# The first chunk of each feed-forward part in the other four PSUM banks

## Chip, core and metric

One core of a Trainium2 chip runs the whole program. The metric is the device time of one execution in microseconds (us). TensorE multiplies, VectorE and ScalarE read its sums out of PSUM (eight banks of 128 x 512 fp32 values), GpSimd does small norm work, SyncE issues the loads.

## What is computed

Two layers of a decoder trunk over 256 tokens of width 1024, in fp32. Each layer has two feed-forward halves around a token mixer:

```python
for l in range(DEPTH):
    x = x + FFN_HALF * swiglu(rmsnorm(x, ffn1_norm[l]), ffn1_w_gate[l], ffn1_w_up[l], ffn1_w_down[l])
    x = x + token_mixing(rmsnorm(x, mix_norm[l]), ...)
    x = x + FFN_HALF * swiglu(rmsnorm(x, ffn2_norm[l]), ffn2_w_gate[l], ffn2_w_up[l], ffn2_w_down[l])

def swiglu(x, w_gate, w_up, w_down):
    return (jax.nn.silu(x @ w_gate) * (x @ w_up)) @ w_down
```

The hidden width is 2816. So there are four feed-forward parts, two in each layer.

## The kernel before

**Numbers.** Every fp32 operand is split into a high part (rounded to the type fp32r) and a low part (the rest). A product is then high x high, low x high and high x low. ScalarE makes the high part of each weight tile (`high`, line 843), VectorE the low part (`low`, line 1086, semaphore low_ready). Weights come as pairs of 128-row blocks through a ring of six slots.

**A feed-forward part** (`ffn`, line 600) runs over 11 chunks of 256 hidden columns. A chunk has four pairs of the gate and up product (`gate_up_pair`), then two pairs of the down product (`wide_pair`). The gate and up product has four rows of 128 hidden columns, n = 0 to 3, the first two gate, the last two up; each accumulates in a bank of its own, 0 to 3, over eight blocks k of x. For each n and k there is a matmul of 512 columns (line 521: high weights by the high and low part of x) and one of 256 columns (line 525: low weights by the high part). The down product accumulates over all chunks in banks 4 to 7, one for each quarter of x (`quarter`).

**After a chunk's four pairs**, ScalarE copies the second half of the gate banks (line 898) and of the up banks (line 900), VectorE adds the first halves (line 1120, which releases gate_summed; line 1128, up_summed), scales the gate by the row of norm factors (line 1122), ScalarE applies silu (line 905), VectorE multiplies (line 1131), and the result is split (lines 910 and 1137, semaphore hidden_low). The first matmul of the next chunk waits for gate_summed, its row n = 2 for up_summed (lines 547 and 549). From the second chunk on, the down product of the chunk before lies between two chunks' gate and up products on TensorE; the first down product comes after the second chunk's gate and up product.

**The start of a part.** x has to be turned (transposed) into 128 x 128 blocks by TensorE (`turn_group`, line 503), in two groups of four blocks. The first group is turned just before the last quarter of the product ahead (`last_pairs`), the second after the first pair of weights. ScalarE and VectorE read the turned blocks out (lines 863 and 1104; semaphores blocks_high and blocks_low). Feed-forward parts turn into banks 4 to 7. Each quarter of the product ahead is added to x by VectorE (`residual`, line 1114, semaphore residual_done), in VectorE's order: quarters 0 to 2, low parts of the first group, quarter 3, low parts of the second group (`add_and_turn`). The first pair is multiplied with high parts alone first, and waits for the low parts (`low_wait`) in its middle. The norm factors are turned into a row in bank 4 (`turn_row`, line 590) between the third and the fourth pair, and ScalarE copies the row out (`copy_row`, line 893) ahead of line 898.

The very first part (layer 0) has no product ahead: x is loaded, and nothing is added. "Turned" in the code marks the other three.

Of the kernel before, what the change touches and what calls it, by code (L numbers as in the profile page):

```python
# [49 lines left out]
DH = 64  # L50
DEPTH = 2
# [30 lines left out]
GAIN_ROWS = (3 * KB + 1) * DEPTH  # L82
# [61 lines left out]
def build(nc, a):  # L144
    ctx = ExitStack()
    with ctx:
# [72 lines left out]
            return gates[:, half, c0 + n * S:c0 + (n + count) * S]  # L219

        BANKS_BEFORE = {ST_FFN1: 0, ST_MIX: 4, ST_O: 8, ST_MERGED: 10, ST_FFN2: 14}
        GROUP_BANKS = {ST_FFN1: (4, 5, 6, 7), ST_MIX: (2, 3, 2, 3), ST_O: (6, 7, 6, 7), ST_MERGED: (2, 3, 2, 3), ST_FFN2: (4, 5, 6, 7)}

        def hT(tile, buf):

            return tile[:, 2 * buf:2 * buf + 2]

        QUARTERS = [(0, 0), (1, 0), (0, 1), (1, 1)]

        def quarter(half, cols):  # L230
            return bank[4 + half + 2 * cols]
# [25 lines left out]
        def value(name, layer, k):  # L257

            return layer * PER_LAYER[name] + (k + CREDIT.get(name, 0))
# [225 lines left out]
        def _(pe):  # L485
# [20 lines left out]
                    if n % 2:  # L506
                        last.then_inc(sem["blocks_turned"], 1)

            def gate_up_pair(layer, p, j, chunk=0, i_pairs=0, release=0, low_wait=None):

                pe.wait_ge(sem["low_ready"], value("low_ready", layer, i_pairs + p + 1))
                slot = PAIR_SLOT[p]
                pair = (2 * j, 2 * j + 1)

                def column(k, n):

                    return slice((k % 2) * 512 + n * P, (k % 2) * 512 + n * P + P)

                def full(k, n):

                    return nc.tensor.matmul(bank[n][:, :], w_high[:, slot, column(k, n)], xT[:, k], start=k == 0, stop=False)  # L521

                def high_part(k, n, weights=w_low, start=False):

                    return nc.tensor.matmul(bank[n][:, 0:S], weights[:, slot, column(k, n)], xT_high[:, k], start=start, stop=k == KB - 1)  # L525

                def low_part(k, n):

                    return nc.tensor.matmul(bank[n][:, S:2 * S], w_high[:, slot, column(k, n)], xT_low[:, k], start=False, stop=False)

                if low_wait:
                    for n in range(4):
                        one = high_part(0, n, w_high, True)
                        if n == 0 and release:
                            one.then_inc(sem["pair_used"], release)
                    for k in pair:
                        for n in range(4):
                            high_part(k, n)
                    low_wait()
                    for n in range(4):  # L540
                        low_part(0, n)
                    for n in range(4):
                        last = full(1, n)
                else:
                    for n in range(4):
                        if j == 0 and n == 0:
                            pe.wait_ge(sem["gate_summed"], value("gate_summed", layer, chunk - 1))
                        if j == 0 and n == 2:
                            pe.wait_ge(sem["up_summed"], value("up_summed", layer, chunk - 1))
                        for k in pair:  # L550
                            one = full(k, n)
                            if n == 0 and k == pair[0] and release:
                                one.then_inc(sem["pair_used"], release)
# [32 lines left out]
            def turn_row(layer, n):  # L586

                pe.wait_ge(sem["norm_ready"], value("norm_ready", layer, n))
                for half in range(HALVES):
                    last = nc.tensor.transpose(bank[4][:, half * P:half * P + P], norm_scale[:, half:half + 1].to_broadcast([P, P]),  # L590
                                               ident[:, :])
                last.then_inc(sem["row_turned"], 1)

# [6 lines left out]
            def ffn(layer, first, stage, turned, chunks_before, after):  # L600
# [9 lines left out]

                    pe.wait_ge(sem["blocks_low"], value("blocks_low", layer, banks_split(stage, 0, 0)))

                gate_up_pair(layer, first, 0, release=2 if turned else 0, low_wait=first_low)

                if turned:
                    pe.wait_ge(sem["residual_done"], value("residual_done", layer, 0 if stage == ST_FFN1 else 8))
                else:
                    pe.wait_ge(x_loaded[1], 16 * HALVES)
                pe.wait_ge(sem["blocks_low"], value("blocks_low", layer, banks_split(stage, 0, 1)))
                turn_group(layer, stage, 1, x)  # L620
                gate_up_pair(layer, first + 1, 1)
                pe.wait_ge(sem["blocks_low"], value("blocks_low", layer, banks_split(stage, 1, 0)))
                gate_up_pair(layer, first + 2, 2)
                turn_row(layer, 3 if chunks_before else 1)
                pe.wait_ge(sem["blocks_low"], value("blocks_low", layer, banks_split(stage, 1, 1)))
                gate_up_pair(layer, first + 3, 3)
# [136 lines left out]
            def branches(layer):  # L763
# [34 lines left out]
                def turn_residual():  # L798
# [11 lines left out]
            nc.tensor.transpose(bank[0][:, 0:GAIN_ROWS], gain_rows[0:GAIN_ROWS, :], ident[0:GAIN_ROWS, 0:GAIN_ROWS]  # L810
                                ).then_inc(gains_turned, 1)
            for layer in range(DEPTH):
                def turn_for_mixing():
# [16 lines left out]
        def _(act):  # L830
# [59 lines left out]
            def copy_row(layer, n):  # L890

                act.wait_ge(sem["row_turned"], value("row_turned", layer, n))
                act.activation(norm_row[:, :], bank[4][:, 0:S], ACT.Copy).then_inc(sem["row_ready"], 1)

            def copy_rest(layer, chunk):

                act.wait_ge(sem["gate_done"], value("gate_done", layer, chunk))
                act.activation(gate_scaled[:, :, :], banks[:, 0:2, S:2 * S], ACT.Copy).then_inc(sem["rest_copied"], 1)  # L898
                act.wait_ge(sem["gate_up_done"], value("gate_up_done", layer, chunk))
                act.activation(up_sum[:, :, :], banks[:, 2:4, S:2 * S], ACT.Copy).then_inc(sem["rest_copied"], 1)  # L900

            def silu_gate(layer, chunk):

# [152 lines left out]

            act.wait_ge(gains_turned, 1)
            for i, g in enumerate((G_FFN1, G_MIX, G_FFN2)):
                act.activation(gains_all[:, :, g:g + KB], bank[0][:, 16 * i:16 * i + 16].rearrange("p (l k) -> p l k", l=DEPTH), ACT.Copy)
            for l in range(DEPTH):  # L1060
                act.activation(gains_all[:, l, G_SUBLN:G_SUBLN + 1], bank[0][:, 48 + l:49 + l], ACT.Copy, scale=1.0 - LAM_INIT[l])
            act.drain().then_inc(gains_ready, 1)

            act.wait_ge(constants_ready, 1)
# [15 lines left out]
        def _(dve):  # L1080
# [36 lines left out]
            def scale_gate(layer, chunk):  # L1117

                dve.wait_ge(sem["rest_copied"], value("rest_copied", layer, 2 * chunk - 1))
                dve.tensor_tensor(gate_scaled[:, :, :], banks[:, 0:2, 0:S], gate_scaled[:, :, :], ALU.add).then_inc(sem["gate_summed"], 1)  # L1120
                dve.drain()
                dve.tensor_tensor(gate_scaled[:, :, :], gate_scaled[:, :, :], norm_row[:, :].unsqueeze(1).to_broadcast([P, 2, S]), ALU.mult  # L1122
                                  ).then_inc(sem["gate_scaled"], 1)

            def multiply_hidden(layer, chunk):

                dve.wait_ge(sem["rest_copied"], value("rest_copied", layer, 2 * chunk))
                dve.tensor_tensor(up_sum[:, :, :], banks[:, 2:4, 0:S], up_sum[:, :, :], ALU.add).then_inc(sem["up_summed"], 1)
# [321 lines left out]
```

## Time and profile before

| | |
|---|---|
| median of 3 runs | 1161.25 us (1161.24 to 1161.34) |
| the profiled execution | 1161.08 us |
| its span, first to last instruction | 1159.3 us |
| TensorE busy | 1148.8 us |
| VectorE busy | 779.6 us |
| ScalarE busy | 639.9 us |
| granted TensorE clock, mean of the core | 1.000 |

The busy time of TensorE counts from a matmul's start to its modelled end; matmuls overlap, so what one costs is read from the distance of two starts. The rows are in microseconds from the span's start. PE is TensorE, DVE is VectorE, ACT is ScalarE.

### The profile page before, as it was taken

Reading aid. Unit: us, or ns where it says so; the run is one execution under the profiler, and the core shown is the slowest. Engines: PE = TensorE matmul, PEld = TensorE weight load, DVE = VectorE, ACT = ScalarE, POOL = GpSimd, SP = SyncE. Lnnn points to the kernel's source line nnn. Section 1 sums busy time; section 2 is a strip of 40 time slices with the busy share of each in tenths; the row PEclk is TensorE's granted clock in tenths of the full one; section 3 lists DMA queues with packets and bytes.
Section 4 is the critical chain, followed back from the end, with each engine's and each line's share of the span. In section 5 each row is a group of like instructions: output and inputs, shape, how many; then the busy total and the mean of one; then the engine's idle time right before and its main releaser. Section 6 shows DMA issues by size and latency. Waiting matters only on the chain.

```text
span 1159.3 us, 16118 instructions
## 1 busy us (share of the span) xinstructions
PE 1148.8 (99%) x5963; PEld 961.0 (83%) x5963; DVE 779.6 (67%) x1072; ACT 639.9 (55%) x936; POOL 72.1 (6%) x81
## 2 busy tenths in 40 slices
PE   8999999999999999999999999999999999999998
PEld 6888888888778888888888888888887888888887
DVE  4766657778857676566677656668687495766655
ACT  6545545657773565455555544556576745555542
POOL 3200000221100000000040000002110000000000
PEclk9999999999999999999999999999999999999999
DMA  9955554454534665556567555536445545656520
GB/s 312 287 192 197 188 185 146 161 167 146 171 136 166 218 218 182 183 184 193 175 156 240 188 182 184 188 103 216 146 153 174 180 142 188 218 186 194 190 84 37
DMA packets 138364, 207.34 MB, mean 179 GB/s; under 512 B 6818, under 2 KB 99028, under 8 KB 138292
## 3 DMA queue, kind: packets, MB, share of 16 engines
q1 hardware_dynamic: 137444, 205.55, 53.8%
q0 software_dynamic: 752, 0.79, 0.8%
q8 instruction: 47, 0.77, 0.3%
q14 instruction: 25, 0.20, 0.1%
q10 hardware_dynamic: 96, 0.02, 0.0%
HBM read 205.29 MB, written 1.05 MB: 178 GB/s over the span
## 4 chain that ended last, share of the span: by engine, by line
PE 96%; ACT 1%; DVE 1%; DMA 1%; issue 0%; SPq 0%; ACTq 0%; DVEq 0%
PE bank L521 27%; PE bank L489 17%; PE bank L493 16%; PE bank L492 16%; PE bank L525 14%; PE bank L503 1%; DMA raw<-in_ffn_w_up 1%; PE bank L705 1%; PE bank L675 1%; PE bank L691 1%; PE bank L690 1%; PE bank L722 1%; DVE probs L1258 0%; DVE oT_low L1097 0%; ACT w_high L843 0%
## 5 line engine op out<-in xcount | busy, mean ns | idle before, releaser
L1086 DVE TENSOR_TENSOR w_low<-raw,w_high 128x1024 fp32r<-128x1024 f32 x388 | 470.7, 1231 | 299.8 <-ACT w_high L843 299.2
L843 ACT ACTIVATE w_high<-raw 128x1024 fp32r<-128x1024 f32 x388 | 403.9, 1056 | 334.1 <-PE bank L525 172.4
L521 PE MATMUL bank<-xT,w_high 128*128 128x512 f32 x1392 | 492.2, 398 | 2.5 <-DVE work L1120 2.0
L525 PE MATMUL bank<-xT,w_low 128*128 128x256 f32 x1408 | 390.3, 280 | 0.0
L521 PEld LDWEIGHTS bank<-xT,w_high 128*128 128x128 f32 x1392 | 261.2, 188 | 67.5 <-issue 2.1
L525 PEld LDWEIGHTS bank<-xT,w_low 128*128 128x128 f32 x1408 | 263.8, 189 | 1.4
L489 PE MATMUL bank<-w_high,xT 128*128 128x512 f32 (+1 forms) x448 | 177.1, 395 | 0.1
L493 PE MATMUL bank<-w_low,xT 128*128 128x512 f32 (+1 forms) x448 | 171.6, 383 | 0.0
L492 PE MATMUL bank<-w_high,xT 128*128 128x512 f32 (+1 forms) x448 | 171.4, 383 | 0.0
L489 PE MATMUL bank<-w_high,oT_high 128*128 128x512 f32 x416 | 163.6, 393 | 0.0
L493 PE MATMUL bank<-w_low,oT_high 128*128 128x512 f32 x416 | 162.6, 391 | 0.0
L492 PE MATMUL bank<-w_high,oT_low 128*128 128x512 f32 x416 | 162.1, 390 | 0.0
L489 PEld LDWEIGHTS bank<-w_high,xT 128*128 128x128 f32 x448 | 84.3, 188 | 20.3 <-issue 5.6
L493 PEld LDWEIGHTS bank<-w_low,xT 128*128 128x128 f32 x448 | 84.2, 188 | 17.1
L492 PEld LDWEIGHTS bank<-w_high,xT 128*128 128x128 f32 x448 | 84.4, 188 | 14.7
L493 PEld LDWEIGHTS bank<-w_low,oT_high 128*128 128x128 f32 x416 | 78.1, 188 | 17.6
L489 PEld LDWEIGHTS bank<-w_high,oT_high 128*128 128x128 f32 x416 | 78.1, 188 | 16.6
L492 PEld LDWEIGHTS bank<-w_high,oT_low 128*128 128x128 f32 x416 | 78.2, 188 | 15.2
L905 ACT ACTIVATE work<-work 128x512 f32<-128x512 f32 x44 | 27.8, 632 | 67.0 <-DVE work L1122 66.9
L426 POOL TENSOR_SCALAR small<-small 128x2 f32<-128x2 f32 x6 | 1.1, 191 | 719.9 <-ACT scratch L880 719.9
L991 ACT ACTIVATE probs<-probs,stats 128x128 f32<-128x128 f32 x64 | 28.3, 446 | 14.2 <-DVE stats L1271 14.2
L1120 DVE TENSOR_TENSOR work<-bank,work 128x512 f32<-128x512 f32 x44 | 30.1, 684 | 7.8 <-ACT work L898 7.8
(129 smaller groups left out, 748.1 us busy)
## 6 DMA issues: line engine op xcount, KB each, us to landing
raw<-in_w_in SPq DMA_DIRECT2D x92, 512.0 KB, 4.5
raw<-in_ffn_w_down SPq DMA_DIRECT2D x88, 512.0 KB, 4.2
raw<-in_ffn_w_gate SPq DMA_DIRECT2D x87, 512.0 KB, 4.0
raw<-in_ffn_w_up SPq DMA_DIRECT2D x87, 512.0 KB, 5.0
raw<-in_w_out SPq DMA_DIRECT2D x16, 512.0 KB, 4.4
raw<-in_w_branch_c SPq DMA_DIRECT2D x8, 512.0 KB, 4.3
raw<-in_w_branch_b SPq DMA_DIRECT2D x4, 512.0 KB, 6.3
raw<-in_w_branch_a SPq DMA_DIRECT2D x4, 512.0 KB, 4.7
```

Source lines behind the costliest of these rows:

```text
L489: first = nc.tensor.matmul(out, left_high, w_high[:, slot, cols], start=start, stop=False)
L492: nc.tensor.matmul(out, left_low, w_high[:, slot, cols], start=False, stop=False)
L493: return nc.tensor.matmul(out, left_high, w_low[:, slot, cols], start=False, stop=stop)
L503: last = nc.tensor.transpose(bank[GROUP_BANKS[stage][2 * group + n // 2]][:, (n % 2) * S + half * P:(n % 2) * S + half * P + P], source[:, ...
L521: return nc.tensor.matmul(bank[n][:, :], w_high[:, slot, column(k, n)], xT[:, k], start=k == 0, stop=False)
L525: return nc.tensor.matmul(bank[n][:, 0:S], weights[:, slot, column(k, n)], xT_high[:, k], start=start, stop=k == KB - 1)
L675: last = nc.tensor.transpose(bank[6 + b // 2][:, (b % 2) * S + half * P:(b % 2) * S + half * P + P], roped[:, half, (b + (n == 3)) * P:(b ...
L843: act.activation(w_high[:, slot], raw[:, in_slot, (p % 2) * 1024:(p % 2) * 1024 + 1024], ACT.Copy).then_inc(sem["high_ready"], 1)
L905: act.activation(silu[:, :, :], gate_scaled[:, :, :], ACT.Silu).then_inc(sem["silu_ready"], 1)
L991: last = act.activation(probs[:, t, cols], probs[:, t, cols], ACT.Exp, bias=neg_max[:, n:n + 1], accum_out=row_sum[:, n:n + 1])
L1086: dve.tensor_tensor(w_low[:, slot], raw[:, FILL_SLOT[p // 2], (p % 2) * 1024:(p % 2) * 1024 + 1024], w_high[:, slot].bitcast(F32), ALU.sub ...
L1120: dve.tensor_tensor(gate_scaled[:, :, :], banks[:, 0:2, 0:S], gate_scaled[:, :, :], ALU.add).then_inc(sem["gate_summed"], 1)
```

## The change

The gate and up product of each part's first chunk (`inner_bank`) goes to banks 4 to 7, that of all other chunks stays in banks 0 to 3. In exchange x is turned into banks 0 to 3, the row of norm factors into bank 0 and the gains of the norms, at the program's start, into bank 3. The second chunk of a part no longer waits for gate_summed and up_summed; instead TensorE waits for row_ready before it. Banks 4 to 7 hold the product ahead until it is added to x. So before the first pair TensorE now waits for the addition of the third quarter; the pair is done for rows 0 to 2 first and for row 3 last, and before row 3 it waits for the addition of the fourth quarter. That wait stood behind the pair before. No instruction of the computation is added or taken away.

```diff
-        GROUP_BANKS = {ST_FFN1: (4, 5, 6, 7), ST_MIX: (2, 3, 2, 3), ST_O: (6, 7, 6, 7), ST_MERGED: (2, 3, 2, 3), ST_FFN2: (4, 5, 6, 7)}
+        GROUP_BANKS = {ST_FFN1: (0, 1, 2, 3), ST_MIX: (2, 3, 2, 3), ST_O: (6, 7, 6, 7), ST_MERGED: (2, 3, 2, 3), ST_FFN2: (0, 1, 2, 3)}
...
+        def inner_bank(chunk):
+
+            return 4 if chunk in (1, CHUNKS + 1) else 0
...
-            def gate_up_pair(layer, p, j, chunk=0, i_pairs=0, release=0, low_wait=None):
+            def gate_up_pair(layer, p, j, chunk, i_pairs=0, release=0, low_wait=None, last_quarter=None):
...
+                b0 = inner_bank(chunk)
...
-                    return nc.tensor.matmul(bank[n][:, :], w_high[:, slot, column(k, n)], xT[:, k], start=k == 0, stop=False)
+                    return nc.tensor.matmul(bank[b0 + n][:, :], w_high[:, slot, column(k, n)], xT[:, k], start=k == 0, stop=False)
...
                 if low_wait:
-                    for n in range(4):
-                        one = high_part(0, n, w_high, True)
-                        if n == 0 and release:
-                            one.then_inc(sem["pair_used"], release)
-                    for k in pair:
-                        for n in range(4):
-                            high_part(k, n)
-                    low_wait()
-                    for n in range(4):
-                        low_part(0, n)
-                    for n in range(4):
-                        last = full(1, n)
+                    for group in ((0, 1, 2), (3,)):
+                        if group == (3,):
+                            last_quarter()
+                        for n in group:
+                            one = high_part(0, n, w_high, True)
+                            if release:
+                                one.then_inc(sem["pair_used"], release)
+                                release = 0
+                        for k in pair:
+                            for n in group:
+                                high_part(k, n)
+                        if group == (0, 1, 2):
+                            low_wait()
+                        for n in group:
+                            low_part(0, n)
+                        for n in group:
+                            last = full(1, n)
                 else:
                     for n in range(4):
-                        if j == 0 and n == 0:
+                        if j == 0 and n == 0 and not inner_bank(chunk - 1):
                             pe.wait_ge(sem["gate_summed"], value("gate_summed", layer, chunk - 1))
-                        if j == 0 and n == 2:
+                        if j == 0 and n == 2 and not inner_bank(chunk - 1):
                             pe.wait_ge(sem["up_summed"], value("up_summed", layer, chunk - 1))
...
-                gate_up_pair(layer, first, 0, release=2 if turned else 0, low_wait=first_low)
+                def fourth_quarter():
+
+                    if turned:
+                        pe.wait_ge(sem["residual_done"], value("residual_done", layer, 0 if stage == ST_FFN1 else 8))
 
                 if turned:
-                    pe.wait_ge(sem["residual_done"], value("residual_done", layer, 0 if stage == ST_FFN1 else 8))
-                else:
+                    pe.wait_ge(sem["residual_done"], value("residual_done", layer, -1 if stage == ST_FFN1 else 7))
+                gate_up_pair(layer, first, 0, chunks_before + 1, release=2 if turned else 0, low_wait=first_low, last_quarter=fourth_quarter)
+                if not turned:
                     pe.wait_ge(x_loaded[1], 16 * HALVES)
...
+                pe.wait_ge(sem["row_ready"], value("row_ready", layer, 2 if chunks_before else 1))
                 chunk(0, 0, True)
...
             def copy_rest(layer, chunk):
 
+                b0 = inner_bank(chunk)
                 act.wait_ge(sem["gate_done"], value("gate_done", layer, chunk))
-                act.activation(gate_scaled[:, :, :], banks[:, 0:2, S:2 * S], ACT.Copy).then_inc(sem["rest_copied"], 1)
+                act.activation(gate_scaled[:, :, :], banks[:, b0:b0 + 2, S:2 * S], ACT.Copy).then_inc(sem["rest_copied"], 1)
```

Left out are the same shift by `b0` in lines 525, 529, 900, 1120 and 1128, bank 0 in place of bank 4 in lines 590 and 893, and bank 3 in place of bank 0 for the gains in lines 810, 1059 and 1061.

## Rows read from the trace of the kernel before

**Rows 1.** The page, busy time of each engine: us, share of the span, instructions.
```profile
PE 1148.8 (99%) x5963; PEld 961.0 (83%) x5963; DVE 779.6 (67%) x1072; ACT 639.9 (55%) x936; POOL 72.1 (6%) x81
```
**Rows 2.** Waits of TensorE: line <- engine and line waited for: us, times, longest.
```profile
PE bank L597 <- POOLq L414: 3.0, 1, 3.0
PE bank L521 <- DVE work L1120: 2.0, 4, 1.4
```
**Rows 3.** Timeline of TensorE, layer 0's second part: start, duration, work [idle, releaser].
```profile
407.78 0.40 PE L521 MATMUL bank<-xT,w_high 128*128 128x512 f32 x1
...
409.86 0.40 PE L521 MATMUL bank<-xT,w_high 128*128 128x512 f32 x1
410.09 0.28 PE L525 MATMUL bank<-xT,w_low 128*128 128x256 f32 x1
410.57 0.47 PE L521 MATMUL bank<-xT,w_high 128*128 128x512 f32 x1 [0.19 <-DVE work L1120]
...
410.98 0.40 PE L521 MATMUL bank<-xT,w_high 128*128 128x512 f32 x1
...
419.81 0.40 PE L521 MATMUL bank<-xT,w_high 128*128 128x512 f32 x1
```
**Rows 4.** Windows there: length, busy us by engine, granted clock, DMA share, GB/s.
```profile
402.00:410.00 8.00, 8.00 (x49) 7.05 (x48) 4.29 (x7) 5.78 (x10) 0.89 (x2) 1.00 0.04 4
410.60:421.00 10.40, 10.40 (x59) 9.05 (x60) 9.94 (x11) 8.31 (x10) 0.00 (x0) 1.00 0.71 237
```
**Rows 5.** Timeline of TensorE, layer 0's first part.
```profile
21.62 0.40 PE L521 MATMUL bank<-xT,w_high 128*128 128x512 f32 x1
...
23.74 0.40 PE L521 MATMUL bank<-xT,w_high 128*128 128x512 f32 x1
...
25.64 0.47 PE L521 MATMUL bank<-xT,w_high 128*128 128x512 f32 x1 [1.38 <-DVE work L1120]
...
26.06 0.40 PE L521 MATMUL bank<-xT,w_high 128*128 128x512 f32 x1
...
33.69 0.40 PE L521 MATMUL bank<-xT,w_high 128*128 128x512 f32 x1
```
**Rows 6.** Timeline of TensorE, second chunk of layer 1's first part.
```profile
597.94 0.40 PE L521 MATMUL bank<-xT,w_high 128*128 128x512 f32 x1
...
599.67 0.39 PE L521 MATMUL bank<-xT,w_high 128*128 128x512 f32 x1
```
**Rows 7.** Timelines of ScalarE and VectorE, layer 0's first part; last, line 1120 of Rows 3.
```profile
23.35 0.37 ACT L893 ACTIVATE norm_row<-bank 128x256 f32<-128x256 f32 x1
...
22.53 2.36 DVE L1086 TENSOR_TENSOR w_low<-raw,w_high 128x1024 fp32r<-128x1024 f32 x2 [1.48 <-ACT w_high L843]
...
27.92 4.63 DVE L1086 TENSOR_TENSOR w_low<-raw,w_high 128x1024 fp32r<-128x1024 f32 x4 [0.26 <-ACT w_high L843]
32.47 0.68 DVE L1137 TENSOR_TENSOR oT_low<-work,oT_high 128x512 fp32r<-128x512 f32 x1
...
409.73 0.69 DVE L1120 TENSOR_TENSOR work<-bank,work 128x512 f32<-128x512 f32 x1 [1.34 <-ACT work L898]
```
**Rows 8.** Timelines of TensorE and VectorE, start of layer 0's second part.
```profile
397.93 0.65 PE L525 MATMUL bank<-xT,w_high 128*128 128x256 f32 x4
...
399.85 1.10 PE L521 MATMUL bank<-xT,w_high 128*128 128x512 f32 x4
400.80 1.03 PE L503 MATMUL bank<-ident,x 128*128 128x128 f32 x8
...
397.18 1.66 DVE L1104 SCALAR_TENSOR_TENSOR xT<-bank,gains_all,xT 128x256 fp32r<-128x256 f32 x4 [0.62 <-ACT xT L863]
398.76 0.68 DVE L1114 SCALAR_TENSOR_TENSOR x<-bank,x 128x512 f32<-128x512 f32 x1
```
**Rows 9.** Chain that ended last, a later chunk of layer 0: start, us, what.
```profile
59.92 0.24 PE bank L521
...
69.46 0.24 PE bank L521
```

More of the change, by code:

```diff
@@ L519, in full @@
                 def full(k, n):
-                    return nc.tensor.matmul(bank[n][:, :], w_high[:, slot, column(k, n)], xT[:, k], start=k == 0, stop=False)
+                    return nc.tensor.matmul(bank[b0 + n][:, :], w_high[:, slot, column(k, n)], xT[:, k], start=k == 0, stop=False)
                 def high_part(k, n, weights=w_low, start=False):
-                    return nc.tensor.matmul(bank[n][:, 0:S], weights[:, slot, column(k, n)], xT_high[:, k], start=start, stop=k == KB - 1)
+                    return nc.tensor.matmul(bank[b0 + n][:, 0:S], weights[:, slot, column(k, n)], xT_high[:, k], start=start, stop=k == KB - 1)
@@ L527, in low_part @@
                 def low_part(k, n):
-                    return nc.tensor.matmul(bank[n][:, S:2 * S], w_high[:, slot, column(k, n)], xT_low[:, k], start=False, stop=False)
+                    return nc.tensor.matmul(bank[b0 + n][:, S:2 * S], w_high[:, slot, column(k, n)], xT_low[:, k], start=False, stop=False)
                 if low_wait:
-                    for n in range(4):
-                        one = high_part(0, n, w_high, True)
-                        if n == 0 and release:
-                            one.then_inc(sem["pair_used"], release)
@@ L589, in turn_row @@
                 for half in range(HALVES):
-                    last = nc.tensor.transpose(bank[4][:, half * P:half * P + P], norm_scale[:, half:half + 1].to_broadcast([P, P]),
+                    last = nc.tensor.transpose(bank[0][:, half * P:half * P + P], norm_scale[:, half:half + 1].to_broadcast([P, P]),
                                                ident[:, :])
@@ L620, in ffn @@
                 turn_group(layer, stage, 1, x)
-                gate_up_pair(layer, first + 1, 1)
+                gate_up_pair(layer, first + 1, 1, chunks_before + 1)
                 pe.wait_ge(sem["blocks_low"], value("blocks_low", layer, banks_split(stage, 1, 0)))
-                gate_up_pair(layer, first + 2, 2)
+                gate_up_pair(layer, first + 2, 2, chunks_before + 1)
                 turn_row(layer, 3 if chunks_before else 1)
                 pe.wait_ge(sem["blocks_low"], value("blocks_low", layer, banks_split(stage, 1, 1)))
-                gate_up_pair(layer, first + 3, 3)
+                gate_up_pair(layer, first + 3, 3, chunks_before + 1)
                 def chunk(i, j, opens):
@@ L809, in _ @@
             pe.wait_ge(rows_loaded, 16 * 4)
-            nc.tensor.transpose(bank[0][:, 0:GAIN_ROWS], gain_rows[0:GAIN_ROWS, :], ident[0:GAIN_ROWS, 0:GAIN_ROWS]
+            nc.tensor.transpose(bank[3][:, 0:GAIN_ROWS], gain_rows[0:GAIN_ROWS, :], ident[0:GAIN_ROWS, 0:GAIN_ROWS]
                                 ).then_inc(gains_turned, 1)
@@ L892, in copy_row @@
                 act.wait_ge(sem["row_turned"], value("row_turned", layer, n))
-                act.activation(norm_row[:, :], bank[4][:, 0:S], ACT.Copy).then_inc(sem["row_ready"], 1)
+                act.activation(norm_row[:, :], bank[0][:, 0:S], ACT.Copy).then_inc(sem["row_ready"], 1)
             def copy_rest(layer, chunk):
+                b0 = inner_bank(chunk)
                 act.wait_ge(sem["gate_done"], value("gate_done", layer, chunk))
-                act.activation(gate_scaled[:, :, :], banks[:, 0:2, S:2 * S], ACT.Copy).then_inc(sem["rest_copied"], 1)
+                act.activation(gate_scaled[:, :, :], banks[:, b0:b0 + 2, S:2 * S], ACT.Copy).then_inc(sem["rest_copied"], 1)
                 act.wait_ge(sem["gate_up_done"], value("gate_up_done", layer, chunk))
-                act.activation(up_sum[:, :, :], banks[:, 2:4, S:2 * S], ACT.Copy).then_inc(sem["rest_copied"], 1)
+                act.activation(up_sum[:, :, :], banks[:, b0 + 2:b0 + 4, S:2 * S], ACT.Copy).then_inc(sem["rest_copied"], 1)
             def silu_gate(layer, chunk):
@@ L1058, in _ @@
             for i, g in enumerate((G_FFN1, G_MIX, G_FFN2)):
-                act.activation(gains_all[:, :, g:g + KB], bank[0][:, 16 * i:16 * i + 16].rearrange("p (l k) -> p l k", l=DEPTH), ACT.Copy)
+                act.activation(gains_all[:, :, g:g + KB], bank[3][:, 16 * i:16 * i + 16].rearrange("p (l k) -> p l k", l=DEPTH), ACT.Copy)
             for l in range(DEPTH):
-                act.activation(gains_all[:, l, G_SUBLN:G_SUBLN + 1], bank[0][:, 48 + l:49 + l], ACT.Copy, scale=1.0 - LAM_INIT[l])
+                act.activation(gains_all[:, l, G_SUBLN:G_SUBLN + 1], bank[3][:, 48 + l:49 + l], ACT.Copy, scale=1.0 - LAM_INIT[l])
             act.drain().then_inc(gains_ready, 1)
@@ L1119, in scale_gate @@
                 dve.wait_ge(sem["rest_copied"], value("rest_copied", layer, 2 * chunk - 1))
-                dve.tensor_tensor(gate_scaled[:, :, :], banks[:, 0:2, 0:S], gate_scaled[:, :, :], ALU.add).then_inc(sem["gate_summed"], 1)
+                b0 = inner_bank(chunk)
+                dve.tensor_tensor(gate_scaled[:, :, :], banks[:, b0:b0 + 2, 0:S], gate_scaled[:, :, :], ALU.add).then_inc(sem["gate_summed"], 1)
                 dve.drain()
@@ L1127, in multiply_hidden @@
                 dve.wait_ge(sem["rest_copied"], value("rest_copied", layer, 2 * chunk))
-                dve.tensor_tensor(up_sum[:, :, :], banks[:, 2:4, 0:S], up_sum[:, :, :], ALU.add).then_inc(sem["up_summed"], 1)
+                b0 = inner_bank(chunk)
+                dve.tensor_tensor(up_sum[:, :, :], banks[:, b0 + 2:b0 + 4, 0:S], up_sum[:, :, :], ALU.add).then_inc(sem["up_summed"], 1)
                 dve.drain()
```

## The prediction

> **What bounds the kernel now.** The busy table comes first: TensorE is busy in 99% of the span, so only time in which TensorE has nothing to do, or does the same work at a slower pace, can be won [rows 1]. The list of TensorE's waits says where it stands still. The first item, 3.0 us, is the start of the program; the largest inside the work is a matmul of line 521 that waits for VectorE's line 1120, four times, 2.0 us in sum, once for 1.4 us [rows 2]. Line 1120 is the sum that frees banks 0 and 1, and four is the number of feed-forward parts: it is the step from each part's first chunk to its second. There alone no down product lies between two chunks (later ones have some 24 matmuls in between), so that TensorE comes to the banks while they are still being read. The timelines of the engines around these four places give the price, since the waits view counts idle time from the modelled end of a matmul and so sees less than was lost.
>
> In these timelines the reader is to look at the starts of the 512-column matmuls. One such matmul and the 256-column one behind it are a step. In the last quarter of the first chunk of layer 0's second part, six steps lie between 407.78 and 409.86, 0.347 us each; then one step takes 0.71 (410.57 less 409.86) and one 0.41; then 25 steps to 419.81 take 0.353 each [rows 3]. So there are two paces for the same instructions, 0.347 and 0.353, and the granted clock is 1.00 (its upper level, 2.4 GHz) in both stretches [rows 4]: the slow pace is not the clock.
>
> **The change part by part.**
>
> *The removed waits.* After the change the second chunk fills banks 0 to 3 while the first one's sums are read from 4 to 7, so it need not wait for gate_summed or up_summed. At layer 0's second part that is worth (0.71 - 0.35) + (0.41 - 0.35) = 0.43 us [rows 3]. Both other turned starts have the same pattern to 0.01 us, so three times 0.43 = 1.29 us. In the very first part the step takes 1.90 (25.64 less 23.74) and the next 0.42, against 0.353 before: 1.61 us [rows 5]. Sum 2.90 us.
>
> *The pace behind it.* After a stop TensorE takes up either pace and keeps it to the end of the chunk: fast in the first part of layer 0 (26.06 to 33.69, 22 steps of 0.347) although 0.353 ran before the stop (21.62 to 23.74, six steps) [rows 5]; slow in layer 0's second part [rows 3], and layer 1's second part is like it; fast in layer 1's first (597.94 to 599.67, five steps of 0.346) [rows 6]. Without a stop I expect the pace of the first chunk to go on, since pair borders with waits already met do not alter it. Then 30 steps change by 0.0065 us = 0.20 us: won in both second parts, lost in layer 0's first, no change in layer 1's first. Net 0.20 us won; the bounds are 0.20 lost (slow goes on in one place and nothing is won in the others) and 0.60 won.
>
> The Trainium skill, TensorE: Matmul & The Clock Gate, section "Wait — 56ns, not 53.3ns?", says that warm back-to-back matmuls step by columns over 2.4 GHz plus about 2.5 ns, one fixed cost per matmul. By that a step would be 325 ns everywhere, with no second pace to win, and the sum would stay 2.90; the trace does not agree, it shows 347 and 353 ns.
>
> *The new wait, row_ready, before the second chunk.* TensorE's whole queue stands behind it, and everyone who waits for matmuls with it. ScalarE's copy of the row is ahead of line 898 on the same queue, and line 1120 waited for that: the new wait always ends before the removed one did. In the first part it ends at 23.35 + 0.37 = 23.72, and a release takes 0.15 (410.42, the end of line 1120, to 410.57); TensorE wants it at 23.74 + 0.35 = 24.09 [rows 3, 5, 7]. That leaves 0.22 us. The second chunk's first weights (half of the two w_low at 22.53) come out at 23.71 + 0.15, the same margin. Cost 0; without that margin it costs what is missing, once.
>
> *What is late next in the first part.* TensorE now asks 1.55 us earlier for everything. The third pair's weights are the first of four w_low from 27.92: 27.92 + 4.63/4 + 0.15 = 29.23, wanted at 24.09 + 16 x 0.353 = 29.74; the hidden values are out at 32.47 + 0.68 + 0.15 = 33.30, wanted at 35.4 [rows 7]. Both on time, by 0.5 and 2.1 us. These times don't move: VectorE and ScalarE read the first chunk's sums, which come when they did.
>
> *Three rows first, the fourth last.* No matmul is added. The same 20 are reordered: 15 for three banks, then 5 for the fourth. In layer 0's second part a 256-column one takes 0.12 (sixteen from 397.93 to 399.85), a 512-column one 0.24 (four from 399.85 to 400.80) [rows 8]. So the wait for the low halves is reached after nine, at 397.93 + 9 x 0.12 = 399.01, instead of 12. Those are the first two of the four at 397.18: 398.01 + 0.15. The fourth row is reached at 399.01 + 3 x 0.12 + 3 x 0.24 = 400.09; the fourth quarter's addition is done at 398.76 + 0.68 + 0.15 = 399.59, 0.50 us ahead [rows 8]. The new wait before the pair, for the third quarter, is met too: that addition stands ahead of the four at 397.18 on VectorE, and the pair starts at 397.93. Cost 0. If the cover is gone, TensorE loses at most what the five matmuls took, 4 x 0.12 + 0.24 = 0.72 us, at three starts (the first part has no such wait): 2.2 us, as the old order had to wait for the same addition behind them.
>
> *Five matmuls in a row into one bank.* Everywhere else four in a row go into one bank at full pace [rows 3], but no three of 256 columns. Lower bound 0; upper bound, if each had to end: 0.28 - 0.12 = 0.16 us [rows 3] three times at three starts, 1.4 us (the first part has stops behind it that hide this). I take 0, as those four are nearest.
>
> *Turned blocks in banks 0 to 3, the row in bank 0, the gains in bank 3, the order of two waits.* Same instructions, same queues, other banks, all read out long before: 0. No DMA and no work of GpSimd is moved; SyncE's loads wait for w_low, which stays where it is.
>
> Sum: 2.90 + 0.20 = 3.10 us. The profiled execution took 1161.08 us, 1.78 more than its span; that part stays. 1161.08 - 3.10 = 1157.98; it lay 0.17 below the median of 1161.25, so 1158.15 us.
>
> **The rivals.**
>
> *The stops go, the paces fall otherwise.* For it: after a stop either pace came up. Against it: nothing stops TensorE any more. 2.90 - 0.20 to 2.90 + 0.60 gives 1158.55 to 1157.75. The skill's single cost per matmul belongs here and would give 1158.35; it is borne out by no step seen.
>
> *The fourth row becomes the wait.* If the addition came 0.5 us later against TensorE than now, up to 2.2 us of the 3.1 are given back: 1158.15 to 1160.3. Serial matmuls in one bank end in the same place, 1159.55. Against it: nothing ahead of that addition on VectorE is changed.
>
> *The first part's stop only moves.* If row or weights slip by more than 0.22 us, or the third pair's by 0.5, up to 1.4 us of that part stay: up to 1159.55. For it: the margins are the smallest of all. Against it: the copies and TensorE's last quarter hang on the same chain, so they slip together.
>
> *The change does nothing here.* Were the waits not what holds TensorE, the time would stay 1161.25. Against it: the stop ends 0.15 us after line 1120, at each place.
>
> *Slower: a slow pace in the later chunks.* All 36 of them run at 0.353 (59.92 to 69.46, nine times three steps of 1.06) [rows 9]. If a new bank order ahead put them on a pace slower by another 0.0065 us, 32 steps x 36 chunks cost 7.5 us: 1165.6. It decides for slower from 26 chunks (5.4 us by 0.21). Against it: they run alike whichever pace the second chunk had.
>
> **How the numbers follow.** Forecast 1158.15 with 0.62; other paces 0.18; fourth row or one bank 0.08; the moved stop 0.07; nothing 0.03; slower 0.02. The range takes in the pace bounds below, 1157.7, and about half of what the third and fourth case can give back above, 1159.2; under 0.12 is left out. About 0.2%, 2.3 us, is what a measurement of this kernel can tell from no change: 1158.93. The forecast, the other paces and a third of the cases that give back are faster by more (0.85), slower 0.02, the rest within (0.13).
>
> **What would show it.** In the profile after, no wait for line 1120 by line 521; the step from first to second chunk at 0.35 us in all four parts; the second chunk at 0.347 in both second parts and 0.353 in layer 0's first; no TensorE idle ahead of the fourth row; row and hidden values before TensorE comes. A wait for the addition (line 1114), the row copy or w_low in these places, or another pace in the later chunks, would make the prediction wrong.

## The result and the profile after

The changed kernel takes 1157.49 us (median of 8 runs, 1157.39 to 1158.16), the kernel before 1161.24 us beside it: the ratio is 0.9969, with a 95% interval of 0.9958 to 0.9979. It is faster by 3.75 us where 3.10 were forecast, and lies 0.2 us below the forecast range. Two later comparisons of the same two kernels gave 0.9972 (0.9962 to 0.9982) and 0.9971 (0.9960 to 0.9982), with 1157.40 and 1157.45 us; beside the runs of the kernel before that they were measured with (1160.94 and 1160.81 us) that is 3.54 and 3.36 us. The profiled execution took 1157.39 us, with a span of 1155.6.

The page's busy times of the changed kernel, in answer to [rows 1]:

```profile
PE 1146.9 (99%) x5963; PEld 960.6 (83%) x5963; DVE 780.3 (68%) x1072; ACT 639.5 (55%) x936; POOL 71.0 (6%) x81
```

Its list of TensorE's waits, in answer to [rows 2] (line 526 is the old 521, 530 the old 525, 534 the old 529, 858 the old 843, 1102 the old 1086, 1137 the old 1120, 1130 the old 1114):

```profile
PE bank L607 <- POOLq L418: 3.0, 1, 3.0
PE bank L720 <- DVE oT_low L1113: 0.8, 2, 0.4
PE bank L730 <- ACT probsT L1016: 0.6, 2, 0.3
PE bank L530 <- ACT xT L878: 0.5, 1, 0.5
PE bank L526 <- DVE w_low L1102: 0.4, 1, 0.4
```

The wait for line 1120 (now 1137) is gone, and no wait for the row or for an addition has come in; the 0.4 us for w_low, ahead of the fourth pair of layer 0's first part, stood in the list before, too. The timeline of TensorE at the border from the first to the second chunk of layer 0's second part, in answer to [rows 3]:

```profile
405.88 0.40 PE L526 MATMUL bank<-xT,w_high 128*128 128x512 f32 x1
...
407.96 0.40 PE L526 MATMUL bank<-xT,w_high 128*128 128x512 f32 x1
...
408.31 0.39 PE L526 MATMUL bank<-xT,w_high 128*128 128x512 f32 x1
...
408.66 0.40 PE L526 MATMUL bank<-xT,w_high 128*128 128x512 f32 x1
...
418.02 0.39 PE L526 MATMUL bank<-xT,w_high 128*128 128x512 f32 x1
```

The border is the step from 407.96 to 408.31: 0.35 us, as any other, where 0.71 stood. Behind it 27 steps to 418.02 take 0.347 each, where 0.353 stood: the pace of the first chunk goes on. The same in layer 0's first part, in answer to [rows 5]:

```profile
21.41 0.40 PE L526 MATMUL bank<-xT,w_high 128*128 128x512 f32 x1
...
23.49 0.39 PE L526 MATMUL bank<-xT,w_high 128*128 128x512 f32 x1
...
23.84 0.39 PE L526 MATMUL bank<-xT,w_high 128*128 128x512 f32 x1
...
24.19 0.39 PE L526 MATMUL bank<-xT,w_high 128*128 128x512 f32 x1
...
34.59 0.39 PE L526 MATMUL bank<-xT,w_high 128*128 128x512 f32 x1
```

Border 0.35 us in place of 1.90. But the fourth pair, which ran at 0.353 in the profile before, runs at 0.347 here (21.41 to 23.49, six steps), and so does the second chunk (23.84 to 34.59, 31 steps). ScalarE's copy of the row in this part, for which the new wait is:

```profile
23.14 0.36 ACT L908 ACTIVATE norm_row<-bank 128x256 f32<-128x256 f32 x1
```

It ends at 23.50, or 23.65 with the 0.15 of a release, and TensorE comes at 23.84: 0.19 us ahead (0.22 forecast).

The start of layer 0's second part, TensorE and VectorE, in answer to [rows 8]:

```profile
396.05 0.52 PE L530 MATMUL bank<-xT,w_high 128*128 128x256 f32 x3
...
397.49 0.87 PE L526 MATMUL bank<-xT,w_high 128*128 128x512 f32 x3
398.20 0.28 PE L530 MATMUL bank<-xT,w_high 128*128 128x256 f32 x1
398.31 0.40 PE L530 MATMUL bank<-xT,w_low 128*128 128x256 f32 x2
398.55 0.28 PE L534 MATMUL bank<-xT,w_high 128*128 128x256 f32 x1
398.67 0.39 PE L526 MATMUL bank<-xT,w_high 128*128 128x512 f32 x1
...
396.88 0.68 DVE L1130 SCALAR_TENSOR_TENSOR x<-bank,x 128x512 f32<-128x512 f32 x1
```

The fourth row is reached 2.15 us after the pair's start (398.20 less 396.05; 2.16 forecast); the addition is done 396.88 + 0.68 + 0.15 = 397.71, 0.49 us ahead (0.50 forecast). The five matmuls into one bank step by 0.12 like the others.

Laid over each other, the two timelines of TensorE draw apart at these places (us): before the first border 0.25; at the four borders 1.62, 0.43, 0.43, 0.43; along the second chunks 0.00, 0.24, 0.03, 0.24. The sum is 3.67 of the 3.7 by which the spans differ. The first 0.25 are no part of the forecast: 0.04 are the faster fourth pair, and 0.21 come in at 17.23 (17.02 after), where TensorE waits for x blocks that ScalarE reads after a weight tile has landed. ScalarE starts on the second tile at 11.05 us before and at 10.86 after:

```profile
11.05 1.06 ACT L843 ACTIVATE w_high<-raw 128x1024 fp32r<-128x1024 f32 x1 [0.77 <-DMA raw<-in_ffn_w_up]
...
10.86 1.06 ACT L858 ACTIVATE w_high<-raw 128x1024 fp32r<-128x1024 f32 x1 [0.58 <-DMA raw<-in_ffn_w_up]
```

### The profile page after: what moved, and what is told of

Its sections match the earlier page's. It is cut to its first block, busy times and chain, and to the rows that moved or that the text cites. A ratio compares the mean times of both kernels' runs of the same rounds, so it can differ in the third digit from the quotient of the medians.

```text
span 1155.6 us, 16118 instructions
## 1 busy us (share of the span) xinstructions
PE 1146.9 (99%) x5963; PEld 960.6 (83%) x5963; DVE 780.3 (68%) x1072; ACT 639.5 (55%) x936; POOL 71.0 (6%) x81
## 3 DMA queue, kind: packets, MB, share of 16 engines
HBM read 205.29 MB, written 1.05 MB: 179 GB/s over the span
## 4 chain that ended last, share of the span: by engine, by line
PE 97%; DVE 1%; DMA 1%; ACT 1%; SPq 0%; issue 0%; ACTq 0%; DVEq 0%
PE bank L526 28%; PE bank L493 17%; PE bank L497 16%; PE bank L496 16%; PE bank L530 14%; PE bank L507 1%; PE bank L720 1%; DMA raw<-in_ffn_w_up 1%; PE bank L690 1%; PE bank L706 1%; PE bank L705 1%; PE bank L737 1%; DVE probs L1276 0%; DVE oT_low L1113 0%; PE bank L730 0%
```

## The experiments

Each kernel stands against the kernel before, run beside it on the same chip (medians of 1160.76 to 1161.1 us).

**The start, and the spread.** Both kernels once more, unchanged.

> The kernel before, once more, for its first microseconds. In the profile of the changed kernel the second weight tile of the program landed 0.19 us earlier (ScalarE starts on it at 10.86 instead of 11.05) and the stop behind it was shorter by as much. Theory: that landing differs from run to run whatever the kernel, so it will lie between 10.8 and 11.2 here, and the pace (one 512-column and one 256-column matmul) of the fourth pair of layer 0's first chunk, which starts after a stop, may be 0.347 or 0.353. Rival: the bank change brings the landing forward; then it is 11.05 here and 10.86 in every kernel with the new banks. Time 1161.0 to 1161.4 either way.

1160.73 us, ratio 0.9999 (0.9990 to 1.0008). The landing was at 10.99. Over all traces of this study ScalarE starts on that tile at 10.58 to 11.26 in five traces with the old banks and at 10.51 to 11.26 in eleven with the new ones; the changed kernel itself shows 10.86, 10.82 and 10.65. In all sixteen the fourth pair of layer 0's first part starts 10.13 to 10.15 us behind it (20.66 behind 10.51, 21.40 behind 11.26): a later landing is paid in full. The rival falls. The fourth pair ran at 0.347 here, at 0.353 in the first profile of the same kernel.

> The changed kernel once more, for its spread. Its runs lay at 1157.4 to 1157.5 and at 1157.85 to 1158.2. Theory: the first four pairs of layer 0 (landing of the loads, and the pace after the stop there, 0.347 or 0.353 for 38 steps, 0.25 us) make that spread; the three other parts take up the fast pace each time. So 1157.4 to 1158.2, the second chunk at 0.347 in all three turned parts, and in layer 0's first part the pace of its fourth pair. Rival: the pace falls by chance in all four parts; then 1157.4 to 1158.4, and one of the turned parts may be slow.

1157.40 us (1157.09 to 1158.45), ratio 0.9972: a spread wider than either case expected. The turned parts' second chunks ran at 0.347, as in every trace without the stops: three of three. Layer 0's fourth pair was fast, and its second chunk too. A third time the same kernel ran beside a later experiment:

> The changed kernel once more on the same chip as the run with the tables later: 1157.1 to 1158.5, a median of 1157.4, some runs over 1157.8.

1157.45 us (1156.89 to 1157.93). This trace has the other case. TensorE in layer 0's first part:

```profile
21.22 0.40 PE L526 MATMUL bank<-xT,w_high 128*128 128x512 f32 x1
...
23.34 0.40 PE L526 MATMUL bank<-xT,w_high 128*128 128x512 f32 x1
...
24.40 0.40 PE L526 MATMUL bank<-xT,w_high 128*128 128x512 f32 x1
...
34.65 0.40 PE L526 MATMUL bank<-xT,w_high 128*128 128x512 f32 x1
```

Fourth pair slow (21.22 to 23.34: six steps of 0.353), second chunk slow (24.40 to 34.65: 29 steps of 0.353). So where nothing stops TensorE the pace goes on, the fast and the slow one; which it is in this part is open: the fourth pair itself starts after a short stop (0.4 us, the w_low of the fourth pair), and it was fast in two profiles of the changed kernel and slow in this one.

**The old waits back**, new banks and order kept.

```diff
-                        if j == 0 and n == 0 and not inner_bank(chunk - 1):
+                        if j == 0 and n == 0:
...
-                        if j == 0 and n == 2 and not inner_bank(chunk - 1):
+                        if j == 0 and n == 2:
```

> The changed kernel with the two removed waits (gate_summed and up_summed of the first chunk, ahead of the second) put back; banks and order of the first pair stay new. Theory: the stops are the gain, 1.6 us in layer 0's first part and 0.43 in each of the others, and after a stop the pace is open (0 to 0.6 us more): 1160.4 to 1161.2. Rival: the gain lies in the new banks or the new order of the first pair: under 1159.

1161.02 us, ratio 1.0000 (0.9991 to 1.0009). Its list of TensorE's waits has the old item back:

```profile
PE bank L526 <- DVE work L1137: 2.0, 4, 1.4
```

The whole gain is in the two waits. The paces behind the four stops were slow, fast, slow, slow here, where the kernel before showed fast, slow, fast, slow: after a stop the pace is open.

**The order of the first pair alone**, in the kernel before: its loops over four rows become loops over rows 0 to 2, then row 3.

> The kernel before with nothing but the first pair's order changed: three rows, then the fourth, five matmuls in a row into one bank; banks and waits are old. Theory: it costs nothing, 1161.1 to 1161.4, and the 20 matmuls take the 2.87 us that they took. Rival, serial matmuls in one bank: up to 0.16 us for each of three matmuls at three starts, up to 1162.6.

1160.94 us, ratio 1.0000 (0.9991 to 1.0010). From its timeline, the pair's first matmul and the transposes behind the pair:

```profile
398.43 0.52 PE L525 MATMUL bank<-xT,w_high 128*128 128x256 f32 x3
...
401.27 0.93 PE L503 MATMUL bank<-ident,x 128*128 128x128 f32 x7
```

2.84 us for the 20 matmuls, 2.87 before [rows 8]. Five in a row into one bank cost nothing.

**The waits gone in the first part alone.**

```diff
-                        if j == 0 and n == 0 and not inner_bank(chunk - 1):
+                        if j == 0 and n == 0 and not (layer == 0 and chunk == 2):
...
-                        if j == 0 and n == 2 and not inner_bank(chunk - 1):
+                        if j == 0 and n == 2 and not (layer == 0 and chunk == 2):
```

> The changed kernel with the old waits back in the three turned parts; only layer 0's first part goes on without them. Theory: the stop of the first part is gone (1.61 us), three stops of 0.43 stay, and the pace behind those three is open (0 to 0.2 us each): 1159.1 to 1159.9. Rival, the first part's stop only moves to a later wait there: 1160.5 or more.

1159.43 us (1158.92 to 1160.21), ratio 0.9988 (0.9979 to 0.9997): 1.3 us of the forecast 1.6 for this part, and within the expected span. But its profiled run, at 1159.83, shows that the stop can come back one chunk later. VectorE, GpSimd and TensorE there:

```profile
36.07 4.61 DVE L1102 TENSOR_TENSOR w_low<-raw,w_high 128x1024 fp32r<-128x1024 f32 x2 [0.65 <-ACT w_high L858]
40.61 0.68 DVE L1137 TENSOR_TENSOR work<-bank,work 128x512 f32<-128x512 f32 x1
...
35.80 1.84 POOL L474 TENSOR_TENSOR gates<-params,trig 128x768 f32<-128x768 f32 x1 [9.66 <-DMA params<-in_swa_sinks]
37.61 3.93 POOL L478 TENSOR_TENSOR gates<-params,trig 128x384 f32<-128x384 f32 x2
...
41.43 0.47 PE L526 MATMUL bank<-xT,w_high 128*128 128x512 f32 x1 [0.67 <-DVE work L1137]
```

While GpSimd builds its rotary tables, two w_low take 4.61 us in place of 2.36, the second chunk's sum is late, and the third chunk's first matmul stands still for 0.7 us. The prediction's list of what is late next ended before this place. In the profile of the changed kernel one w_low is stretched (2.63 us) and the sum is out 0.5 us before TensorE comes. In the same profile the same place in layer 1's first part is tighter still. Its tables run from 600.6 to 605.9 us, two w_low take 2.88 and 2.02 us, and the sum ends 0.24 us before the third chunk's first matmul, of which a release takes 0.15:

```profile
610.27 0.68 DVE L1137 TENSOR_TENSOR work<-bank,work 128x512 f32<-128x512 f32 x1
...
611.19 0.40 PE L526 MATMUL bank<-xT,w_high 128*128 128x512 f32 x1
```

Whether that costs the changed kernel anything was tried by moving the tables:

```diff
+                pool.wait_ge(sem["hidden_low"], value("hidden_low", layer, 4))
                 pool.wait_ge(trig_loaded, 16)
```

> The changed kernel in which GpSimd builds its rotary tables (lines 474 and 478, 5.5 us of work, at 36 us in layer 0) only after the fourth chunk of each layer's first part, some 40 us later. In the profile of the changed kernel one w_low on VectorE beside these tables took 2.63 us in place of 1.23, and the sum that the third chunk of layer 0 waits for was out 0.5 us before TensorE came; in the run with the waits removed in the first part alone two were stretched and TensorE stood still there for 0.7 us. Theory: this is what makes the slower runs of the changed kernel (up to 1158.45); with the tables later no w_low is long while TensorE is near, the fastest runs stay at 1157.1 to 1157.4 and none lies above 1157.9. Rival: the slower runs come from elsewhere (the landing of the first loads, the pace): the spread stays 1157.1 to 1158.4.

1157.45 us (1157.15 to 1158.04), the same as the changed kernel beside it (1157.45). GpSimd and VectorE:

```profile
77.31 1.84 POOL L475 TENSOR_TENSOR gates<-params,trig 128x768 f32<-128x768 f32 x1 [51.70 <-DVE oT_low L1156]
...
36.44 1.23 DVE L1103 TENSOR_TENSOR w_low<-raw,w_high 128x1024 fp32r<-128x1024 f32 x1 [0.42 <-ACT w_high L859]
```

The stretch is gone from this place (a w_low beside the tables at 78 us takes 2.16 us now) and the spread stays; the theory that it makes the spread falls. Three of eight runs still lie 0.4 to 0.6 us over the median; what sets them apart was not found.

**The cover of the moved wait.** Two unused sums ahead of the fourth quarter's addition, in the new order and in the old one.

```diff
                 blocks_low(layer, stage, 0, gain)
+                if stage != ST_MIX:
+                    for _ in range(2):
+                        dve.tensor_reduce(small[:, 0, 8:12]..., masks[:, :, :]..., axis=AXIS_X, op=ALU.add)
+                        dve.drain()
                 residual(layer, 3, product, normed)
```

> The changed kernel with two sums of 512 elements on VectorE (1.2 to 1.4 us, their result unused) ahead of the fourth quarter's addition in the three turned feed-forward parts. It measures the cover of the moved wait. Theory: the addition had 0.50 us in hand at the fourth row (0.43 in layer 1's first part), so TensorE stops there for 0.7 to 0.9 us three times: 2.1 to 2.7 us more than the changed kernel, and the waits view names the addition. Rival, the cover is larger or a stop there is made up later: under 1 us more.

1160.93 us, 3.5 more than the changed kernel, and more than expected. Its list of waits:

```profile
PE bank L530 <- DVE x L1130: 2.4, 3, 0.9
```

VectorE's timeline at the start of layer 0's second part:

```profile
396.93 1.44 DVE L1193 TENSOR_REDUCE small<-masks 128x4 f32<-128x512 f32 x2
398.45 0.69 DVE L1130 SCALAR_TENSOR_TENSOR x<-bank,x 128x512 f32<-128x512 f32 x1
```

The addition came 1.52 us later, not 1.2 to 1.4 (398.45 less 396.93, the place that the sums took). 1.52 less the cover of 0.5 is 1.0, three times 3.1 us; the timelines of the two kernels draw apart by 1.05, 1.11 and 1.06 us at the three starts, 3.2 in sum, and by 0.3 in between, which was not followed. The mechanism holds, the wait named is the addition.

> The kernel before with the same two sums of 512 elements on VectorE at the same place. There the wait for the addition stands behind the whole pair, 0.72 us later. Theory: cover 0.50 + 0.72 = 1.2 us, so at most 0.2 us is lost at each of three starts, 0 to 0.6 us more than the kernel before. Rival, another wait in this stretch has less cover than that (the second group's low halves, behind the same VectorE queue): over 1 us more.

1163.44 us, 2.7 more than the kernel before, where at most 0.6 was expected: here the rival holds. From its list of waits:

```profile
PE bank L521 <- DVE xT L1104: 0.6, 3, 0.3
```

At layer 0's second part, ScalarE's first sum of squares and TensorE's third pair:

```profile
401.27 1.06 ACT L880 ACTIVATE scratch<-x 128x1024 f32<-128x1024 f32 x1 [3.12 <-DVE x L1114]
...
405.33 0.50 PE L521 MATMUL bank<-xT,w_high 128*128 128x512 f32 x1 [0.16 <-DVE xT L1104]
```

In the old order, too, a late addition is paid: 0.2 us ahead of the second group's transposes, and another 0.4 at the third pair (405.33), which waits for the second group's low halves. Together that is 0.7 to 0.8 us at each of three starts, 2.2 in sum. So that the old order had 0.72 us more cover helped little, since the same addition also holds ScalarE's squares (they start at 401.27, and at 399.48 in the kernel before) and the second group behind them.

**The pace.** The inner order of each row, in the changed kernel:

```diff
                         for k in pair:
                             one = full(k, n)
                             if n == 0 and k == pair[0] and release:
                                 one.then_inc(sem["pair_used"], release)
+                        for k in pair:
                             last = high_part(k, n)
```

> The changed kernel with another order inside each row of every pair: both 512-column matmuls, then both 256-column ones, in place of 512, 256, 512, 256. Same matmuls, same banks. It asks whether the two paces (0.347 and 0.353 us for 512 + 256) belong to the alternation of long and short matmuls. Theory: the pace is a pattern of TensorE's own pipeline, which repeats every two or three steps and is started by what ran before; another order gives another pattern, the same in all chunks, or again two. If each matmul cost what it does in the product passes (0.227 for 512, so 0.114 for 256) a step would be 0.341, and 36 chunks of 32 steps gain 0.012 each, 14 us: 1143 to 1158. Rival, the slow pace of the later chunks comes from other engines' access to memory in steady state: then it stays 0.353 there, 1157.4.

1150.38 us, ratio 0.9914 (0.9900 to 0.9927), 7.1 us under the changed kernel. TensorE in a later chunk (x2 are two matmuls):

```profile
443.21 0.63 PE L526 MATMUL bank<-xT,w_high 128*128 128x512 f32 x2
443.68 0.39 PE L530 MATMUL bank<-xT,w_low 128*128 128x256 f32 x2
...
449.48 0.63 PE L526 MATMUL bank<-xT,w_high 128*128 128x512 f32 x2
```

18 steps in 6.27 us, 0.348 each, in place of 0.353 [rows 9]. The gate and up products of the 36 later chunks take 400.9 us in this trace, in place of 406.5 in that of the changed kernel: 5.5 us. The down products between them run faster, too, 174.4 us in place of 176.1. The same edit in the kernel before:

> The kernel before, with only the order inside a row changed to 512, 512, 256, 256. In the changed kernel this order gave every later chunk one pace, 0.348 a step in place of 0.353, and 7.1 us. Theory: the pace belongs to the order of long and short matmuls alone, so the old banks and waits keep their stops and gain the same: 1160.9 - 7.1 = 1153.8, 1153.4 to 1154.4. Rival, the new banks are needed for it: over 1156.

1152.95 us, ratio 0.9931 (0.9915 to 0.9946): 8.2 us, 1 more than expected. In its profile the second tile landed at 10.58 in place of 11.05, and the two second chunks that were slow before gained 0.2 us each. The order works without the new banks. The waits of line 1120 stay (2.0 us, four times).

> The changed kernel with 512, 256, 256, 512 inside each row, so that in a row of rows long ones and short ones stand in twos, as in the order 512, 512, 256, 256, but begin with a single long one. Theory: what counts is how often a long and a short one alternate: one change in two matmuls here as there, so a step of 0.348 and 1150.4, 1150.0 to 1151.2. Rival, what counts is that the row begins with two long ones while its bank is new: then 0.353 and 1157.4.

1150.08 us, ratio 0.9905 (0.9890 to 0.9921). The same pace again, 12 steps of 0.348:

```profile
445.13 0.62 PE L526 MATMUL bank<-xT,w_high 128*128 128x512 f32 x2
...
449.31 0.62 PE L526 MATMUL bank<-xT,w_high 128*128 128x512 f32 x2
```

> The changed kernel with the rows of a pair in twos: four 512-column matmuls, then four 256-column ones. Half the changes between long and short. Theory: the cost sits at the changes: from 0.353 with a change after every matmul to 0.348 with one after two, so about 0.3455 with one after four, 3 us under 1150.4: 1147 to 1149. Rival, the order 512, 512, 256, 256 has already reached what matmuls of these two lengths cost (0.348): 1150.4, or a little more where a row's last matmul comes later for the readers of its bank.

1154.35 us, ratio 0.9942. Eight steps take 2.80 us, 0.350 each:

```profile
445.29 1.09 PE L526 MATMUL bank<-xT,w_high 128*128 128x512 f32 x4
...
448.09 1.09 PE L526 MATMUL bank<-xT,w_high 128*128 128x512 f32 x4
```

Half as many changes between long and short are not better but worse than twos. "The cost sits at the changes" falls; that the order sets the pace stands, and why does not follow from these runs. The last kernel joins the order in twos with the later tables:

> The changed kernel with 512, 256, 256, 512 inside each row and the tables later: the version that should be fastest. Theory: both gains add up: 1150.1 at the middle as with the order alone, spread under 0.5 us. Rival: with a faster TensorE the loads of the first part become the wait: 1150.5 or more.

1150.06 us, ratio 0.9908 (0.9893 to 0.9923): no more than the order alone. The three kernels with twos in the new banks, 1150.1 to 1150.4, are the fastest of the study, some 7 us under the changed kernel.

## Why the prediction was right or wrong

*The removed waits* were sized right: 2.90 forecast, 1.62 and three times 0.43 in the trace, and with the waits back the time is that of before.

*The pace behind them* is the first of two steps that failed, and it failed in its size. "I expect the pace of the first chunk to go on" was right, in all traces without the stops, fast and slow. But "lost in layer 0's first" took the slow pace of the fourth pair from a single trace as a property of that place. That pair starts after a stop of its own, and its pace is as open as the others: fast in the profile after and in the second one, slow in the third. So a loss of 0.20 stood in the sum that the profile after does not have. And in both second parts the won pace measured 0.24, not 0.20: 0.20 in the chunk itself, as forecast, and 0.04 in the first matmuls of the down product behind it, which the sum left out (eleven of them took 2.56 us behind the slow chunk, from 421.93, and 2.52 behind the fast one, from 419.41). Together 0.3 us: 2.90 + 0.51 in place of 2.90 + 0.20. The 0.51 lie within the bounds given for the pace, 0.20 lost to 0.60 won, and by themselves would have left the time within the range (1161.25 - 2.90 - 0.51 = 1157.84).

*The start* is the second step that failed, and the one that puts the time outside the range: neither the sum nor the range has a term for it. The landing of the second tile moved by 0.2 us between the two profiles, and by 0.7 over all traces. Each such tenth goes straight into the time, since TensorE waits for that chain at 17 and at 21 us. The third profile of the changed kernel shows it: there layer 0's first part has the slow pace of the forecast, and still it took 1157.45 us, as its landing came at 10.65, 0.40 earlier than in the kernel before. What sets the landing is open. The first comparison had the kernel before at 1161.24, the later ones at 1160.76 to 1161.1. The range of 0.45 below the forecast allowed for the paces, not for this.

*The new wait, the moved wait, the one bank, the other banks* cost nothing, as forecast: no wait of that kind in the list, the row's margin 0.19 against 0.22, the fourth row's cover 0.49 against 0.50. That cover is real: it is paid for when it is used up.

*What is late next*: weights and hidden values of the second chunk were on time, as forecast. One place was overlooked, the third chunk's wait for the second one's sum, which has 0.5 us in hand in layer 0 and 0.1 in layer 1, and at which 0.7 were lost in one trace of a kernel with the same first part.

*The rivals.* The stop that only moves came up in that one trace. The other paces happened in layer 0's first part. The slower case did not: all 36 later chunks of the changed kernel kept 0.353 in its first and third profile; in the second, one of the 36 ran at 0.347.

## What to carry over

Where one matmul stream feeds alternating sets of banks, the first round is the one without other work in between; giving it the idle set removes a wait that the waits view undersells, and the distance of two starts gives its price. Before a number from one trace enters a sum, ask whether it stands behind a stop or a first load: what is open there belongs in the range. And a pace difference of under 2% on the bounding engine is worth an experiment of its own: here the order of long and short matmuls gave twice what the removed waits gave.

## What was not expected of the hardware

The same matmuls of 512 and 256 columns at the same granted clock (1.00) run at two paces, 0.347 and 0.353 us for the two [rows 3, 4]. Behind a stop either came up, and it then lasted until the end of the chunk; in the later chunks, behind a down product, it was 0.353 in all but one chunk of one trace of the changed kernel. In the orders 512, 512, 256, 256 and 512, 256, 256, 512 a step in those chunks is 0.348, and in fours 0.350. Why is open.

A subtraction on VectorE of two SBUF tiles takes 1.23 us alone and up to 2.9 beside GpSimd's table building, while the sum of a PSUM bank and a tile (line 1137) kept its 0.68. The Trainium skill, SBUF — State Buffer, section "Who interferes with whom", says that a VectorE instruction with two inputs in SBUF contends with a GpSimd instruction that reads SBUF, and one with at most one such input, outside the modes that use two ports, does not. The trace agrees, with 2.63 and 0.68 us.
